# A two-block float32 network on one core: 512-column products for the first mixer's branches, a new order of 512- and 256-column products in the feed-forward projections, later spreading of the inverse roots, and both ends of the kernel reordered

**Trace summary.** The page is one execution under the profiler, slowest core; times in us unless marked ns, Lnnn a source line. Parts: engine busy times, 40 slices in busy tenths (PEclk is TensorE's granted clock), DMA queues, the critical chain, the costliest instruction groups (busy, mean ns, idle before and its releaser), DMA issues.

```text
span 1062.4 us, 18504 instructions
## 1 busy us (share of the span) xinstructions
PE 1050.5 (99%) x7128; PEld 960.9 (90%) x7128; DVE 769.4 (72%) x945; ACT 580.5 (55%) x810; POOL 184.0 (17%) x209
## 2 busy tenths in 40 slices
PE   9999999999999999999999999999999999999997
PEld 8899999998888888899888888999999988888887
DVE  5799875648999996468777765666665687787552
ACT  5745799346656554367544454546566365444442
POOL 0300000222321220022322220010000223222200
PEclk9999999999999999999999999999999999999999
DMA  8744366645766757466766575654444466664751
GB/s 258 217 141 157 120 206 200 229 159 160 197 183 174 196 158 222 137 193 190 195 179 192 148 204 164 221 181 154 159 148 154 136 170 195 190 193 140 213 166 40
DMA packets 289747, 186.97 MB, mean 176 GB/s; under 512 B 6703, under 2 KB 286326, under 8 KB 289686
## 3 DMA queue, kind: packets, MB, share of 16 engines
q1 hardware_dynamic: 289566, 186.02, 59.7%
q10 hardware_dynamic: 120, 0.09, 0.0%
HBM read 184.94 MB, written 1.08 MB: 175 GB/s over the span
## 4 chain that ended last, share of the span: by engine, by line
PE 92%; DVE 3%; ACT 2%; DMA 1%; SPq 1%; issue 0%; ACTq 0%; DVEq 0%
PE psum L1794 36%; PE psum L1831 20%; PE psum L1795 18%; PE psum L1787 4%; PE psum L1789 4%; PE psum L1788 4%; DVE wl L1213 1%; PE psum L1890 1%; PE psum L1857 1%; PE psum L1891 1%; PE psum L1892 1%; ACT wh L567 1%; PE psum L2077 1%; DMA raw<-in_w_in 1%; PE psum L2105 1%; ACT parts L601 1%
## 5 line engine op out<-in xcount | busy, mean ns | idle before, releaser
L1794 PE MATMUL psum<-parts,wh 128*128 128x512 f32 x1628 | 576.9, 399 | 0.0
L1213 DVE TENSOR_TENSOR wl<-raw,wh 128x2048 fp32r<-128x2048 f32 (+3 forms) x210 | 415.3, 1995 | 107.6 <-ACT wh L567 107.4
L1795 PE MATMUL psum<-parts,wl 128*128 128x256 f32 x1628 | 457.2, 281 | 0.0
L1794 PEld LDWEIGHTS psum<-parts,wh 128*128 128x128 f32 x1628 | 306.0, 188 | 76.3 <-DVE wl L1213 0.5
L567 ACT ACTIVATE wh<-raw 128x2048 fp32r<-128x2048 f32 (+3 forms) x211 | 330.0, 1584 | 47.2 <-PE psum L1789 36.1
L1795 PEld LDWEIGHTS psum<-parts,wl 128*128 128x128 f32 x1628 | 307.6, 189 | 0.1
L1831 PE MATMUL psum<-parts,wh 128*128 128x256 f32 x1376 | 252.3, 285 | 0.2 <-DVE wl L1213 0.2
L1831 PEld LDWEIGHTS psum<-parts,wh 128*128 128x128 f32 x1376 | 214.7, 192 | 3.1 <-issue 2.0
L1831 PE MATMUL psum<-parts,wl 128*128 128x256 f32 x688 | 194.3, 283 | 0.0
L924 ACT ACTIVATE page_q<-psum 128x512 f32<-128x512 f32 x68 | 40.6, 597 | 167.4 <-PE psum L1795 167.4
L1831 PEld LDWEIGHTS psum<-parts,wl 128*128 128x128 f32 x688 | 131.9, 192 | 0.0
(11 more groups left out here) (244 smaller groups left out, 947.2 us busy)
## 6 DMA issues: line engine op xcount, KB each, us to landing
raw<-in_ffn_w_in SPq DMA_DIRECT2D x88, 512.0 KB
raw<-in_w_in SPq DMA_DIRECT2D x24, 1024.0 KB
raw<-in_w_up SPq DMA_DIRECT2D x48, 512.0 KB
raw<-in_w_mix_in SPq DMA_DIRECT2D x20, 1024.0 KB
raw<-in_ffn_w_out SPq DMA_DIRECT2D x32, 448.0 KB
raw<-in_w_down SPq DMA_DIRECT2D x24, 512.0 KB
raw<-in_ffn_w_out SPq DMA_DIRECT2D x16, 512.0 KB
raw<-in_w_attn_br SPq DMA_DIRECT2D x4, 1024.0 KB
```

Of the source, the lines that this page charges most:

```text
L1213: dve.tensor_tensor(place(wl, u), place(raw, u), place(wh, u).bitcast(F32), ALU.subtract).then_inc(rest, 1)
L1794: mm(ps, w, both.rearrange("p h t -> p (h t)"), start=first, stop=False)
L1795: return mm(ps[:, 0:T], wl[:, slot, w0:w0 + P], both[:, 0, :], start=False, stop=last)
```

**Old kernel.**

| | before |
|---|---|
| time, median of 3 runs | 1060.05 us (1059.98 to 1060.81) |
| the profiled execution: time / span | 1064.18 us / 1062.4 us |
| TensorE products (PE) busy | 1050.5 us, 99% of the span, 7128 products |
| TensorE weight loads (PEld) busy | 960.9 us, 90% |
| VectorE (DVE) busy | 769.4 us, 72% |
| ScalarE (ACT) busy | 580.5 us, 55% |
| GpSimd (POOL) busy | 184.0 us, 17% |
| memory traffic | 186.97 MB, mean 176 GB/s |
| granted TensorE clock | 0.999 |

**Reference program.**

```python
def first_block(x, ...):
    h = rmsnorm(x) @ w_in                       # 1024 -> 6984 columns
    ...
    ya = (ya * gelu(lru_gate)) @ w_lru_br       # branch YA, 1024 x 1024
    yb = attention(...) @ w_attn_br             # branch YB, 1024 x 1024
    merged = sigmoid(gate_a) * ya + sigmoid(gate_b) * yb
    x = x + merged @ w_out
    up = rmsnorm(x) @ w_up                      # up projection, 1024 -> 6144
    x = x + (gelu(conv(up[:, :3072])) * up[:, 3072:]) @ w_down
    return x + sigmoid(rmsnorm(x) @ w_ple_gate) * (p @ w_ple_proj)

def second_block(x, ...):
    x = x + 0.5 * swiglu_ffn(rmsnorm(x), w_in_1, w_out_1)     # 1024 -> 5632, 2816 -> 1024
    ...                                                       # mixer
    x = x + 0.5 * swiglu_ffn(rmsnorm(x), w_in_2, w_out_2)
    return rmsnorm(x) * final_norm
```

**Change tried.**

1. Seven of the eight units of the first mixer's branches YB and YA take a 512-column and a 256-column product in place of three; ScalarE copies the low half out of PSUM and VectorE adds the main half to it. The eighth unit keeps three.
2. In the up projections a step takes both column halves of a unit (two banks): 512, 512, 256, 256 columns. In the down projections it takes two rows of the weights with one bank in the same order, but for the last output tile, which keeps three products.
3. `spread_inv` in the up projections stands a quarter of a unit later, `key_spread` half a unit later.
4. Start: the ones are written first and the warm-up products are 4 and 1 (2, 1 and 3 before); the first unit is rounded between the first four and the last four scaled inputs; the first norm's inverse root stands ahead of a remainder; the passes with rounded weights of unit 1 stand ahead of the remainder pass of unit 0.
5. End: each tile is multiplied by the final gain right after it is summed; the last four scaled copies are shared by ScalarE and VectorE.
6. After the side input's projection a rounding stands two copies earlier.

```diff
+        BRANCH_BASE = (3, 5, 1, 3, 5, 1, 3)
@@ ScalarE
-            gained_high(0, 8)
+            gained_high(0, 4)
             round_unit(0)
+            gained_high(4, 4)
...
-            for u in range(U["YB"], U["WO"]):
-                round_unit(u + 2)
+            for n in range(8):
+                round_unit(U["YB"] + n + 2)
+                if n < 7:
+                    group_done(group(U["YB"]) + n)
+                    if n >= 4:
+                        act.wait_ge(branch_done, n - 3)
+                    act.activation(logit[:, n % 4, :].rearrange("p (a t) -> p a t", a=2), low_part(BRANCH_BASE[n]),
+                                   ACT.Copy).then_inc(branch_low, 1)
...
-            for f in range(4):
-                act.wait_ge(fin_turned, f + 1)
-                h, i = f // 2, f % 2
-                act.activation(xtok[:, i, h * 512:(h + 1) * 512], fin_banks[f][:, :], ACT.Copy, scale=rms[:, i:i + 1]).then_inc(fin_copied, 1)
+            for h in range(2):
+                act.wait_ge(fin_turned, 2 * h + 1)
+                act.activation(xtok[:, 0, h * 512:(h + 1) * 512], fin_banks[2 * h][:, :], ACT.Copy, scale=rms[:, 0:1]).then_inc(fin_copied, 1)
@@ VectorE
+            norm_diag(0)
             rest_half(1, 1, rest, rounded, 2)
-            norm_diag(0)
...
+            def gated_sum(n, page):
...
+                dve.tensor_tensor(both.rearrange("p (a t) -> p a t", a=2), main_part(BRANCH_BASE[n]),
+                                  both.rearrange("p (a t) -> p a t", a=2), ALU.add).then_inc(read_d, 1)
+                dve.wait_ge(read_d, READ_BY["D"][g + 1])
+                part = page[:, 2 * m:2 * m + 2, :].rearrange("p a t -> p (a t)")
+                dve.scalar_tensor_tensor(out=part, in0=part, scalar=1.0, in1=both, op0=ALU.add, op1=ALU.mult).then_inc(branch_done, 1)
...
+            def final_tile(k):
+                dve.wait_ge(read_d, READ_BY["D"][group(U["DN3"])] + k + 1)
+                dve.tensor_scalar(page_g[:, k, :], x[:, k, :], param("final_norm_2", k), None, ALU.mult).then_inc(xn_done, 1)
...
                     add(c)
+                    if name == "DN3":
+                        final_tile(c)
...
+            for h in range(2):
+                dve.wait_ge(fin_turned, 2 * h + 2)
+                dve.tensor_scalar(xtok[:, 1, h * 512:(h + 1) * 512], fin_banks[2 * h + 1][:, :], rms[:, 1:2], None,
+                                  ALU.mult).then_inc(fin_copied_d, 1)
@@ TensorE
+            def both_halves(u, base, both, t0=0, ks=range(K), before=None):
+                for k in ks:
+                    if before:
+                        before(k)
+                    w = [k * 256 + s * P for s in range(2)]
+                    for s in range(2):
+                        mm(banks[base + s], wh[:, u % RING, w[s]:w[s] + P], both[:, t0 + k, :, :].rearrange("p h t -> p (h t)"),
+                           start=(k == 0), stop=False)
+                    for s in range(2):
+                        ins = mm(banks[base + s][:, 0:T], wl[:, u % RING, w[s]:w[s] + P], both[:, t0 + k, 0, :],
+                                 start=False, stop=(k == K - 1))
+                return ins
...
             def split_pair(u, base, i3=0, both=xx, t0=0):
                 unit_ready(u, i3)
-                split_half(u, 0, base, both, t0)
-                split_half(u, 1, base, both, t0).then_inc(mm_done, 1)
+                both_halves(u, base, both, t0).then_inc(mm_done, 1)
...
-                spread_inv(n)
-                pe.wait_ge(signal, readers[before + (4 if n == 3 else 3)])
-                split_pair(u + 1, RING_BASE[1], 0, both, t0)
+                unit_ready(u + 1)
+                pe.wait_ge(signal, readers[before + (4 if n == 3 else 3)])
+                both_halves(u + 1, RING_BASE[1], both, t0, range(2))
+                spread_inv(n)
+                both_halves(u + 1, RING_BASE[1], both, t0, range(2, K)).then_inc(mm_done, 1)
...
-            keep_clock(2)
+            pe.wait_ge(consts, 1)
+            keep_clock(4)
...
-                if e % 2:
-                    keep_clock(e)
+                if e == 1:
+                    keep_clock(1)
...
+            pe.wait_ge(early_round, 1)
+            half_pair(1, 0, (0, 1), **raw_parts)
             unit_ready(0)
             for k in range(K):
                 ins = mm(bank(0)[0:72, 0:T], wl[:, 0, w[k]], hh[:, 16 + k, :], start=False, stop=(k == K - 1))
             ins.then_inc(mm_done, 1)
             pe.wait_ge(early_half, 1)
-            half_pair(1, 0, **raw_parts)
-            unit_ready(1)
-            spread_inv(0)
-            half_pair(1, 1, **raw_parts).then_inc(mm_done, 1)
+            half_pair(1, 0, (2,), **raw_parts)
+            pe.wait_ge(rounded, 2)
+            spread_inv(0)
+            half_pair(1, 1, (0, 1), **raw_parts)
+            unit_ready(1)
+            half_pair(1, 1, (2,), **raw_parts).then_inc(mm_done, 1)
...
-            key_spread()
             dots(4)
-            pair(6)
+            pair(6, between=key_spread)
...
-                hidden_pair(U["YB"] + m, 16)
+                branch_unit(n, 16)                 # both_halves for n < 7, three products for n = 7
...
-                                ins = split_product(ps, u % RING, w0 + k * P, hidden[:, k0 + k, :, :], first, last)
+                        for two in range(0, nk, 2) if c < 7 else ():
+                            ks = range(two, min(two + 2, nk))
+                            for k in ks:
+                                if c == 0 and r == 2:
+                                    pe.wait_ge(lo_done, lows + k0 + k + 1)
+                                mm(ps, wh[:, u % RING, w0 + k * P:w0 + k * P + P],
+                                   hidden[:, k0 + k, :, :].rearrange("p h t -> p (h t)"), start=(k0 + k == 0), stop=False)
+                            for k in ks:
+                                ins = mm(ps[:, 0:T], wl[:, u % RING, w0 + k * P:w0 + k * P + P], hidden[:, k0 + k, 0, :],
+                                         start=False, stop=(k0 + k == sum(pieces) - 1))
```

More of the change, by code:

```diff
@@ L249, in build @@
         turned_x = (banks[3], banks[4], banks[5], banks[6])
-        fin_banks = [banks[1], banks[3], banks[5], banks[0]]
+        fin_banks = [banks[1], banks[3], banks[5], banks[4]]
         table1 = nc.dram_tensor("table1", (8, REL), F32).ap()
@@ L323, in build @@
         merged_done = sem("merged_done")
+        branch_low, branch_done = sem("branch_low"), sem("branch_done")
         early_round, early_half = sem("early_round"), sem("early_half")
@@ L333, in build @@
         lam_ready = sem("lam_ready")
-        fin_turned, fin_copied, stored = sem("fin_turned"), sem("fin_copied"), sem("stored")
+        fin_turned, fin_copied, fin_copied_d, stored = sem("fin_turned"), sem("fin_copied"), sem("fin_copied_d"), sem("stored")
         block = ctx.enter_context(nc.Block())
@@ L519, in _ @@
                 for i in range(2):
-                    sp.wait_ge(fin_copied, 2 * h + i + 1)
+                    sp.wait_ge((fin_copied, fin_copied_d)[i], h + 1)
                     sp.dma_start(o[:, i, h * 512:(h + 1) * 512], xtok[:, i, h * 512:(h + 1) * 512]).then_inc(stored, 16)
@@ L997, in _ @@
             norm_high(2)
+            round_unit(U["PR"] + 2)
             for m in range(2, 4):
                 evac(group(U["PR"]) + m, page_g[:, 2 * m:2 * m + 2, :])
-            round_unit(U["PR"] + 2)
             for m in range(4):
@@ L1083, in _ @@
             act.wait_ge(inv_done, 7)
-            for f in range(4):
-                act.wait_ge(fin_turned, f + 1)
-                h, i = f // 2, f % 2
-                act.activation(xtok[:, i, h * 512:(h + 1) * 512], fin_banks[f][:, :], ACT.Copy, scale=rms[:, i:i + 1]).then_inc(fin_copied, 1)
+            for h in range(2):
+                act.wait_ge(fin_turned, 2 * h + 1)
+                act.activation(xtok[:, 0, h * 512:(h + 1) * 512], fin_banks[2 * h][:, :], ACT.Copy, scale=rms[:, 0:1]).then_inc(fin_copied, 1)
         @block.gpsimd
         def _(pool):
+            pool.memset(ones[:, :], 1.0).then_inc(consts, 1)
             pool.memset(ident[:, :], 0.0).then_inc(pool_seq, 1)
-            pool.memset(ones[:, :], 1.0).then_inc(consts, 1)
             pool.memset(eps[:, :], EPS).then_inc(consts, 1)
@@ L1555, in _, with gated @@
             rest_unit(28)
-            def gated(name, m, page):
+            def gated(name, m, page, ps=None):
                 g = group(U[name]) + m
+                ps = bank(g) if ps is None else ps
                 dve.wait_ge(mm_done, g + 1)
                 part = page[:, 2 * m:2 * m + 2, :].rearrange("p a t -> p (a t)")
-                dve.scalar_tensor_tensor(out=part, in0=part, scalar=1.0, in1=bank(g)[:, :], op0=ALU.add,
+                dve.scalar_tensor_tensor(out=part, in0=part, scalar=1.0, in1=ps[:, :], op0=ALU.add,
                                          op1=ALU.mult).then_inc(read_d, 1)
+            def gated_sum(n, page):
```

(101 more changed lines are left out.)

**Predicted.** TensorE, busy 99% of the span, was taken to bound the kernel through the distances between product starts. Terms 0.8 + 3.0 + 2.6 + 1.0 = 7.4 us gave 1052.6 us; with a little for the order, 1052.0 us, range 1043 to 1056 us.

**After the run.** The kernel now needs 0.66% less time.

The changed kernel took 1053.89 us (median of 4 runs, 1053.09 to 1054.60), the kernel before, beside it, 1060.43 us (4 runs, 1059.98 to 1062.09). The ratio is 0.9934, with a 95% interval of 0.992 to 0.9949. In a second comparison the changed kernel took 1053.29 us (6 runs, 1052.96 to 1054.96) against 1061.47 us (9 runs, 1056.74 to 1064.03), ratio 0.9932, interval 0.9911 to 0.9953. Note how much wider the times of the kernel before are spread; this turns out to be the point.

The account below looks back on a forecast made before the run.

Parts of the forecast that it names:

- The order: Products as 512, 512, 256, 256 columns, with the same products, columns and weight loads: likeliest gain near zero.
- The forecast tail of 5 ns a pair: Less likely gain from the order of products: 5 ns a pair would be 8 us over 1628 pairs.
- The feared opposite: Two adjacent 512-column products with fresh weights cost 8 ns a pair more: 13 us, near 1065 us; slower by over 0.2%: 0.05.
- The branches: Seven branch units, 112 pairs: a pair in place of three products saves 0.007 us each, 0.8 us.
- The later spreads: Products with ones placed later take away waits on TensorE's path: 1.6 us and 1.4 us, together 3.0 us.
- The spread among the query units: Later spread among the query units: takes away a wait on the path, 1.6 us.
- The end: End of the kernel: shorter chain through the root about 1.4 us, sharing the copies about 1.2 us; 2.6 us.
- The part through the final gain, the last square and the root: End: with seven tiles multiplied earlier, the chain through last square, its sum and root loses about 1.4 us.
- The shared copies: End: sharing the four copies, which took 2.42 us, saves about 1.2 us.
- The start: Start: first products no longer wait for all eight scaled inputs ahead of the first rounding; estimated 1.0 us.

Follow-up runs that it names:

- groups of four: Changed kernel with four 512-column products and then four of 256 in the same places; 1056.63 us against 1061.10 us for the kernel before, ratio 0.9948.

**Why the prediction was right and where it was wrong.**

The time was forecast at 1052.0 us, with a range of 1043 to 1056 us, and measured at 1053.89 us. The direction and the range held; of the terms, most did not.

**The main cause.** The gain has two parts. The first is the new order of 512, 512, 256, 256 columns: it holds every up and down stretch at about 348 ns a pair (a 512- and a 256-column product), where the old alternation of the kernel before ran each stretch at either 346.7 or 353.3 ns, and more often at the slow pace (11 of 18 traced stretches). With the order alone changed the kernel took 1058.65 us against 1061.10 us. The second part, by the medians the larger one, is the rest of the change, which brings it down by another 4.6 us in the span (1055.6 to 1051.0 us), 4.8 us in the time: the later products with ones gave 3.2 us of it, the end 1.4 us and the branches 1.3 us, and up to 1.3 us was given back in the first down projection. With the rest alone changed and the old alternation kept, the kernel took 1059.59 us, only 1.5 us less than before. Its traced execution ran all six stretches at the slow pace and also lost 1.5 us to a drop of the clock; against the execution of the kernel before that was slow throughout as well, its span is 3.7 us shorter (1062.4 to 1058.7 us).

**The order, forecast near zero.** This is the step that missed: 353 ns was read from a single trace and taken for the price of the alternation, and from equal products, columns and loads it was argued that their order would change little. Against an execution that is slow throughout, the order alone is worth 6.8 us of span; against the median of before, 2.45 us, for that kernel's executions mix both paces, as its three traces show. The forecast tail of 5 ns a pair was what the first two traces differ by, 353.3 against 348.3. The feared opposite, two 512-column products behind one another that expose a load, did not come; groups of four, though, gave 350.8 ns in the up projections and took 1056.63 us.

A rule for this spacing does not carry over. The Trainium skill (page "TensorE: Matmul & The Clock Gate", section "Back-to-back issue gap") says that in a stream of loads and products both set the spacing, and gives about 131 ns for a product of 512 columns in such a stream and N/2.4 + 2.5 ns for a single gap. By the second figure a pair would take an estimated 325 ns; no whole stretch here has less than 346.7, and in the changed kernel's first up projection a 512-column product starts 233 ns (median) ahead of the next product. The measurements decide.

**The branches, forecast 0.8 us.** They gained 1.30 us (46.08 to 44.78 us), because 112 pairs went from 360 ns to 348.3 and not to 353. The mechanism was right and its price too small, for the same reason as above: with the old alternation kept, the branches gained 0.75 us (45.33 us).

**The later spreads, forecast 3.0 us.** The products with ones that spread the inverse roots were placed later, so that TensorE would no longer stand waiting for a root. They gave 3.2 us, near the forecast, but by two errors that cancel. In the three up projections the changed kernel is 0.72, 0.97 and 0.71 us shorter than the kernel with the order alone changed, 2.4 us in all where waits of 1.4 us had been counted. More than the wait went: in the first of them the product with ones starts 0.11 us behind the product before it, where it started 0.64 us behind, and only 0.36 us of that was a wait. The spread among the query units was counted at 1.6 us and brought 0.8 us: from the products with ones at 41 us to the end of this stage it is 143.4 us in both traces of the changed kernel, against 144.2 us with the order alone changed. TensorE was 1.9 us ahead after the second query unit, 0.8 us after the fourth. There it waits for a remainder that VectorE writes behind its selection of the largest scores, in the timeline of the changed kernel:

```profile
62.87 0.23 DVE L1388 TENSOR_SCALAR mask<-page_y 128x128 f32<-128x128 f32 x1
63.02 2.28 DVE L1222 TENSOR_TENSOR wl<-raw,wh 128x2048 fp32r<-128x2048 f32 x1
...
65.35 0.50 PE L1878 MATMUL psum<-parts,wh 128*128 128x256 f32 x2 [0.93 <-DVE wl L1222]
```

The remainder's write begins as soon as the mask is done; TensorE, being early, waits for its end. About half of the wait was moved and not removed.

**The end, forecast 2.6 us.** It gained 1.4 us (8.94 to 7.56 us). The part through the final gain, the last square and the root was sized right at 1.4 us. The shared copies, forecast at 1.2 us, brought nothing: from the first store's issue to the end of the span it is 4.5 us in both kernels.

**The start, forecast 1.0 us.** Next to nothing of it reached the rest of the kernel. TensorE is 0.6 us ahead after the index query units (25.63 to 25.01 us), but at the products with ones at 41 us, in the kernel before and then in the changed one, the lead is down to 0.05 us:

```profile
41.03 1.05 PE L1972 MATMUL psum<-ones,logit 128*128 128x1 f32 x8
40.98 1.05 PE L2025 MATMUL psum<-ones,logit 128*128 128x1 f32 x8 [0.42 <-ACT logit L750]
```

There the changed kernel waits for a tile that ScalarE writes. In its second trace this wait is 0.9 us, and the products start at 41.46 us, later than before.

**What was not forecast.** The side input's units became 0.5 us shorter (30.6 to 30.1 us); a rounding stands two copies earlier there, which was not run alone. The first output projection became 0.3 to 0.4 us longer: in its first unit a weight load, at 232.16 us, waits 0.33 us for ScalarE's last piece of the merged branches. And the first down projection gave back 0.7 to 1.3 us against the kernel with the order alone changed. In the changed kernel VectorE has no pause there:

```profile
388.99 1.80 DVE L1222 TENSOR_TENSOR wl<-raw,wh 128x1024 fp32r<-128x1024 f32 x1
390.71 0.68 DVE L1632 TENSOR_TENSOR page_x<-psum,page_q 128x512 f32<-128x512 f32 x1
391.42 0.76 DVE L1644 TENSOR_TENSOR page_x<-page_x,root 128x256 f32<-128x256 f32 x2
392.10 0.42 DVE L1671 TENSOR_TENSOR page_g<-page_x 128x256 f32<-128x256 f32 x1
392.52 1.02 DVE L1661 SCALAR_TENSOR_TENSOR logit<-page_x,prm,logit 128x255 f32<-128x255 f32 x2
393.46 1.79 DVE L1222 TENSOR_TENSOR wl<-raw,wh 128x1024 fp32r<-128x1024 f32 x1
...
395.30 0.50 PE L2341 MATMUL psum<-parts,wh 128*128 128x512 f32 x1 [1.40 <-DVE wl L1222]
```

VectorE is still at the last outputs of the up projection (which ended on TensorE at 387.97 us), and the third remainder of the down projection comes behind them, so TensorE waits 1.4 us. The wait belongs to an early TensorE and not to the order as such: the unchanged kernel waits 1.1 and 1.0 us there in the two executions whose first up projection took 135.6 us, and not at all in the one where it took 138.07 us.

**How the terms came out at 1052.** The listed terms summed to 7.4 us, and the parts other than the order in fact gave 4.6 us; the order, listed at near zero, gave 2.45 us in the median. That the forecast lies 2 us from the measured time rests on errors that cancel: what the start and the shared copies did not bring, and what the first down projection gave back, the order, the branches and the side input made up.

**What stays open.** What decides which of the two paces a stretch of the alternation takes was not found. In one execution the pace changed between the first up and the first down projection, where TensorE waited 1.0 us, and in other executions between stages; in another the pace stayed over a wait of 1.1 us there. A new start of the stream seems to draw it anew, but this was only seen, not tested. Nor does it look like an even draw in every kernel: with the rest alone changed all six traced stretches were slow, and its ten runs lie within 2.7 us, where 21 runs of the kernel before lie within 8.1 us. Its up projections also pass from bank to bank after each pair; whether that bears on the pace was not tested.

**What to carry to other kernels.**

When one execution of a kernel has been profiled, a stream's pace in it may be one of several: profile it twice or more, and compare the spread of the times, before a pace is used as a price. For TensorE-bound kernels the order of products of different sizes is worth a test in runs of two as well as of four, for the paces measured here lie between 346.7 and 353.3 ns a pair with the same work. A wait taken from TensorE's path counts only as far as the supplier of its next weights is early too; look at what VectorE finishes last in that stretch.

**What the runs showed of the hardware.**

- The same alternating stream of 512- and 256-column float32 products, with a fresh weight load for each, ran at 346.7 or 353.3 ns a pair for a whole stretch of 60 to 140 us, at full granted clock. At the slow pace the distances repeat every three pairs, at the fast one every two pairs or every pair. Groups of two ran at 348.3 (349.1 in two of the down projections) and groups of four at 350.8 (350.0 there).
- Longer runs of one size were not cheaper: from runs of two to runs of four the pair became 2.5 ns dearer in the up projections.
- In two of the four traces of kernels with the new start, the granted clock fell to 1.2 GHz in the stretch between 65 and 70 us (0.66 on the mean of that stretch) and rose again to 2.4 GHz. From the products with ones at 41 us to the end of the fourth query unit these two took 31.9 us, against 30.4 us in the two traces without the drop. Right before, TensorE had stood for about 1 us (0.91 to 0.95 us), in all four of these traces, so the pause alone does not explain it; none of the four traces with the old start shows a drop there.
